# V of two prompt tiles as whole blocks against weight matrices made on chip

**Profiler page.** The page is one execution under the profiler, slowest core; times in us unless marked ns, Lnnn a source line. Parts: engine busy times, 40 slices in busy tenths (PEclk is TensorE's granted clock), DMA queues, the critical chain, the costliest instruction groups (busy, mean ns, idle before and its releaser), DMA issues.

```text
span 1959.1 us, 18953 instructions
## 1 busy us (share of the span) xinstructions
PE 1551.5 (79%) x6535; PEld 620.6 (32%) x6535; DVE 1240.8 (63%) x3197; ACT 271.9 (14%) x650; POOL 1230.6 (63%) x1302
## 2 busy tenths in 40 slices
PE   7997869977789868896878767778997766666677
PEld 4573435632243622242343512124454000000010
DVE  1489876599765776367744788975458954544420
ACT  2321212101131011011211001021111000000000
POOL 0125575666777665567776676774676777677773
PEclk9999889987899989898988977887898676666679
DMA  8869999999999999999999999999899999999998
GB/s 308 290 237 396 364 409 409 386 409 391 410 409 410 409 405 410 410 377 410 409 387 409 409 409 409 402 398 392 338 409 409 409 409 409 410 410 409 409 409 320
DMA packets 219744, 765.32 MB, mean 391 GB/s; under 512 B 26592, under 2 KB 34336, under 8 KB 218624
## 3 DMA queue, kind: packets, MB, share of 16 engines
q0 software_dynamic: 186608, 686.24, 88.4%
q1 hardware_dynamic: 30640, 74.94, 10.2%
q10 hardware_dynamic: 2400, 2.92, 0.4%
HBM read 756.81 MB, written 7.19 MB: 390 GB/s over the span
## 4 chain that ended last, share of the span: by engine, by line
PE 30%; DMA 29%; DVE 21%; POOL 13%; issue 6%; ACT 2%; SPq 0%; DVEq 0%; POOLq 0%; ACTq 0%
DMA rows<-in_v,pair_idx 22%; PE acc L1088 9%; DVE rows L1822 8%; POOL rows L718 7%; POOL rows L708 6%; DMA rows<-in_u,eidx 5%; PE F L765 4%; PE F L1017 3%; PE F L979 3%; PE F L940 2%; DVE work L1701 1%; DVE work L1709 1%; PE F L895 1%; DVE work L1703 1%; DVE work L1761 1%
## 5 line engine op out<-in xcount | busy, mean ns | idle before, releaser
L1088 PE MATMUL acc<-rows,spread_w 128*32 128x512 f32 x2560 | 778.3, 742 | 305.1 <-DMA rows<-in_v,pair_idx 304.3
L1822 DVE CUSTOM_DVE_ANT_0 rows<-rows,xps 128x1024 f32<-128x1024 f32 x640 | 763.2, 1218 | 398.2 <-DMA rows<-in_u,eidx 396.0
L708 POOL DMA_INDIRECT rows<-in_u,eidx x640 | 606.7, 948 | 330.3 <-issue 159.3
L718 POOL DMA_INDIRECT rows<-in_v,pair_idx x640 | 612.6, 957 | 295.5 <-issue 155.5
L1088 PEld LDWEIGHTS acc<-rows,spread_w 128*32 128x32 f32 x2560 | 112.6, 119 | 860.7 <-DMA rows<-in_v,pair_idx 705.5
L1017 PE MATMUL F<-work,wblk 128*128 128x128 f32 x640 | 81.7, 284 | 13.5 <-DMA wblk<-in_w_q 11.4
L1017 PEld LDWEIGHTS F<-work,wblk 128*128 128x128 f32 x640 | 76.2, 197 | 30.1 <-issue 16.5
L765 PE MATMUL F<-wblk,work 128*128 128x512 f32 (+1 forms) x192 | 81.8, 574 | 2.7 <-ACT work L1216 2.7
L979 PE MATMUL F<-w_o_all,work 128*128 128x512 f32 x160 | 76.2, 625 | 4.5 <-ACT work L1325 2.5
L765 PE MATMUL F<-wblk,keys_all 128*128 128x512 f32 (+1 forms) x96 | 48.4, 589 | 15.7 <-ACT work L1216 14.2
L1017 PEld LDWEIGHTS F<-work,w_q_kept 128*128 128x128 f32 x480 | 56.9, 198 | 10.9 <-issue 10.1
(11 more groups left out here) (276 smaller groups left out, 1435.6 us busy)
## 6 DMA issues: line engine op xcount, KB each, us to landing
wblk<-in_w_in SPq DMA_DIRECT2D x40, 512.0 KB, 6.8
wblk<-in_w_q SPq DMA_DIRECT2D x40, 512.0 KB, 7.8
rows<-in_u,eidx POOLq DMA_INDIRECT x640, 11.2
rows<-in_v,pair_idx POOLq DMA_INDIRECT x640, 11.4
rows<-in_w_in POOLq DMA_DIRECT2D x4, 2048.0 KB, 12.7
rows<-in_w_q POOLq DMA_DIRECT2D x10, 512.0 KB, 13.6
w_o_all<-in_w_o SPq DMA_DIRECT2D x8, 512.0 KB, 7.6
w_q_kept<-in_w_q SPq DMA_DIRECT2D x6, 512.0 KB, 12.7
```

Of the source, the lines that this page charges most:

```text
L708: nc.gpsimd.indirect_dma_start(row_slot[u_place(n) % SLOTS], None, a["u"], bass.IndirectOffsetOnAxis(eidx[:, t % 2, pick:pick + 1], 0)).th ...
L718: nc.gpsimd.indirect_dma_start(row_slot[v_place(n) % SLOTS], None, a["v"], bass.IndirectOffsetOnAxis(pair_idx[:, t % 2, item:item + 1], 0) ...
L1088: last = mm(acc[lo:lo + ROPE, 512 * c:512 * c + 512], spread_w[:, g % 2, at:at + ROPE], row_slot[v_place(q) % SLOTS][:, 512 * c:512 * c + ...
L1822: v.tensor_tensor_reduce(row_slot[at % SLOTS], row_slot[at % SLOTS], xps[:, :], 1.0, 0.0, ALU.mult, ALU.add, dots[:, g % 2, k:k + 1]).then ...
```

**Timings so far.**

| what | before |
|---|---|
| median of 3 runs (range) | 1959.09 us (1958.73 to 1962.38) |
| profiled execution, span | 1959.1 us |
| moved by DMA, mean rate | 765.32 MB, 391 GB/s |
| PE busy | 1551.5 us (79%) |
| DVE busy | 1240.8 us (63%) |
| POOL busy | 1230.6 us (63%) |
| ACT busy | 271.9 us (14%) |
| chain that ended last | PE 30%, DMA 29%, DVE 21%, POOL 13% |

**Reference program.**

```python
def one_block(xb):
    q = (xb @ w_q).reshape(blk, PEER_HEADS, 2, PEER_DK // 2)
    s = jnp.einsum('thpd,hpnd->thpn', q, sub_keys)
    top_s, top_i = lax.top_k(s, PEER_TOPK)
    ...
    cand_idx = top_i[:, :, 0, :, None] * PEER_N_KEYS + top_i[:, :, 1, None, :]
    ...
    g = jax.nn.softmax(best_s.astype(jnp.float32), axis=-1).astype(xb.dtype)
    u = jnp.take(u_tab, expert, axis=0)
    a = jax.nn.gelu(jnp.einsum('td,thkd->thk', xb, u), approximate=False) * g
    v = jnp.take(v_tab, expert, axis=0)
    return jnp.einsum('thk,thkd->td', a, v)
```

**Modification.** Tiles 0 and 1 take their V rows as before. Tiles 2 and 3 gather none: for each token a matrix of 128x128 weights (block of V, row in the block) is made on PE as the product of two one-hot matrices that DVE writes from the picks, ACT copies it to SBUF, and then each of the 128 blocks of 128 consecutive V rows is loaded once and multiplied with the weights of both tiles. The sample tile gathers V rows by token, and DVE adds each, times its weight, to a sum in PSUM. The order of the ring is now a list: 224 units beside the attention steps, with 192 V sets; then units, one-hot quads of four tokens and the other 64 V sets; then the last units, 128 sample sets and the 128 blocks mixed. The weights of the blocks lie over buffers of the attention steps. The sums after the output projection of tiles 1, 2 and 3 go to DRAM and come back through a slot. Five blocks of w_q are kept in SBUF in place of six, so one more is loaded for each tile after the first.

```diff
+PAIR_TILES = 2
+DENSE = (2, 3)
+Y_ORDER = (0, 1, 4, 2, 3)
+EIDX_OF = (0, 1, 0, 1, 2)
...
-Q_KEPT = 6
+Q_KEPT = 5
 HELD = min(SLOTS, HP - Q_KEPT)
...
-ENDS = (24, 66, 132, 195, 257)
+ENDS = (24, 60, 117, 171, 224)
+FRONT = ENDS[-1]
+V0_FROM, V0_END = 24, 134
+V1_FROM, V1_FRONT = 140, 64
+V_SETS = PAIR_TILES * PICKS
+QUADS = P // 4
+OH = 6
+LAST_BLOCKS = 4
 EARLY = ((("keys", 2), ("keys", 3), ("keys", 3), ("pairs", 1), ("best", 2), ("best", 3), ("places", 1), ("picks", 1), ("gates", 1))
          + tuple(("project", b) for b in range(4, IN_BLOCKS - 2)))
...
+def late_steps():
+
+    out = [("weights", WEIGHED_LATE), ("prep", 0), ("weigh", WEIGHED_LATE)]
+    number, q = FRONT, PICKS + V1_FRONT
+    for k in range(QUADS // 2):
+        out += [("unit", number), ("quad", 2 * k), ("add", q), ("unit", number + 1), ("quad", 2 * k + 1), ("add", q + 1)]
+        number, q = number + 2, q + 2
+    out += [("unit", number), ("unit", number + 1), ("prep", 1)]
+    number += 2
+    for k in range(QUADS // 2, QUADS):
+        out += [("unit", number), ("quad", 2 * k), ("add", q), ("quad", 2 * k + 1), ("add", q + 1)]
+        number, q = number + 1, q + 2
...
+    out += [("squares", 1), ("init", 0)]
+    gathers = []
+    for n in range(number, UNITS * TILES):
+        gathers += [("unit", n), None]
+    gathers += [("gelu_last", 0), ("gated_last", 0), ("finish", 1)]
+    gathers += [("item", p) for p in range(PICKS)]
+    blocks, ahead = 0, len(gathers) - 8
+    for i, one in enumerate(gathers):
+        if one:
+            out.append(one)
+        while blocks < KEYS - LAST_BLOCKS and (blocks + 1) * ahead <= (i + 1) * KEYS:
+            out.append(("block", blocks))
+            blocks += 1
+        if blocks == KEYS - LAST_BLOCKS and (KEYS - 1) * ahead <= (i + 1) * KEYS:
+            out.append(("blocks", 0))
+            blocks = KEYS
+    return out
...
+def ring():
+
+    out = []
+    for number in range(FRONT):
+        sets = [("v", q) for q in sets_at(number)]
+        if sets and sets[0] == ("v", PICKS):
+            out.append(("h", 1))
+        out += [("u", DOTS * number)] + sets[:1] + [("u", DOTS * number + 1)] + sets[1:]
+    for step, i in late_steps():
+        if step == "unit":
+            out += [("u", DOTS * i), ("u", DOTS * i + 1)]
+        elif step == "add":
+            out.append(("v", i))
+        elif step == "init":
+            out += [("h", 2), ("h", 3)]
+        elif step == "block":
+            out.append(("d", i))
+        elif step == "blocks":
+            out += [("d", n) for n in range(KEYS - LAST_BLOCKS, KEYS)]
+        elif step == "item":
+            out.append(("x", i))
+    return out
+
+
+RING = ring()
+PLACE = {entry: place for place, entry in enumerate(RING)}
...
+        WEIGHTS = KEYS * P
+        dense = [arena[:, WEIGHTS * j:WEIGHTS * j + WEIGHTS].rearrange("p (i n) -> p i n", i=KEYS) for j in range(2)]
+        picks_t = [arena[:, 2 * WEIGHTS + 384 * j:2 * WEIGHTS + 384 * j + 384].rearrange("p (c n) -> p c n", c=3)
+                   for j in range(2)]
+        oh_at = 2 * WEIGHTS + 768
+        assert oh_at + OH * 2 * KEYS <= begins[12]
+        one_hot = arena[:, oh_at:oh_at + OH * 2 * KEYS].rearrange("p (s c n) -> p s c n", s=OH, c=2)
+        iota = gap
...
+                    if 1 <= t < SAMPLE and hp == ring_first(t) + WB:
+                        sp.wait_ge(h_ok, 2 * t + 2)
+                        sp.dma_start(h_d[t - 1], hbuf[:, :]).then_inc(h_saved, 16)
...
+            for place, (kind, n) in enumerate(RING):
+                if kind == "u":
+                    gather_u(place, n)
+                elif kind == "v":
+                    gather_v(place, n)
+                elif kind == "x":
+                    gather_x(place, n)
+                elif kind == "h":
+                    pool.wait_ge(h_saved, 16 * n)
+                    wait_slot(place)
+                    pool.dma_start(row_slot[place % SLOTS], h_d[n - 1]).then_inc(row_in[place % SLOTS], 16)
+                else:
+                    wait_slot(place)
+                    pool.dma_start(row_slot[place % SLOTS], a["v"][KEYS * n:KEYS * n + KEYS, :]
+                                   ).then_inc(row_in[place % SLOTS], 16)
...
+                    pe.wait_ge(row_in[PLACE["h", t] % SLOTS], row_count(PLACE["h", t]))
+                    h = slot_of("h", t)
...
+            def dense_quad(c):
+
+                bank = f4(c % 3)
+                if c >= 3:
+                    pe.wait_ge(ev_dense, c - 2)
+                elif c == 2:
+                    pe.wait_ge(spread_ok, WEIGHED_LATE + 1)
+                for i in range(4):
+                    n = 4 * c + i
+                    pe.wait_ge(oh_ok, n + 1)
+                    mm(bank[:, i, :], one_hot[:, n % OH, 1, :], one_hot[:, n % OH, 0, :], start=True, stop=True
+                       ).then_inc(mm_dense, 1)
...
+            def first_dense():
+
+                pe.wait_ge(ev_dense, 2 * QUADS)
+                pe.wait_ge(ev_split, 2)
+                for j in range(2):
+                    place = PLACE["h", DENSE[j]]
+                    pe.wait_ge(row_in[place % SLOTS], row_count(place))
+                    for half in range(2):
+                        last = mm(F[2 * j + half][:, :], ident[:, :], row_slot[place % SLOTS][:, 512 * half:512 * half + 512],
+                                  start=True, stop=False, skip_group_check=True)
+                    last.then_inc(h_used, 1)
+
+            def add_block(n, j):
+
+                place = PLACE["d", n]
+                pe.wait_ge(row_in[place % SLOTS], row_count(place))
+                for half in range(2):
+                    last = mm(F[2 * j + half][:, :], dense[j][:, n, :], row_slot[place % SLOTS][:, 512 * half:512 * half + 512],
+                              start=False, stop=(n == KEYS - 1), skip_group_check=True)
+                return last
...
+            def dense_copy(c):
+
+                j, at = divmod(c, QUADS)
...
+                act.wait_ge(mm_dense, 4 * c + 4)
+                copy(dense[j][:, :, 4 * at:4 * at + 4], f4(c % 3).rearrange("p t i -> p i t")).then_inc(ev_dense, 1)
...
+            def split_picks(j):
+
+                t = DENSE[j]
+                picked = eidx[:, EIDX_OF[t], :]
+                dve.wait_ge(gated_ok, (j + 1) * PICKS // GROUP)
+                v.tensor_scalar(split[0].bitcast(U32), picked, 7, None, ALU.logical_shift_right)
+                link(v.tensor_scalar(split[1].bitcast(U32), picked, KEYS - 1, None, ALU.bitwise_and))
+                v.tensor_copy(split[2], split[0].bitcast(U32))
+                v.tensor_copy(split[3], split[1].bitcast(U32)).then_inc(eidx_f_ok, 1)
...
+            def dense_quad(c):
+
+                j, at = divmod(c, QUADS)
+                if at == 0:
+                    dve.wait_ge(ev_split, j + 1)
+                if c == 0:
+                    dve.wait_ge(gap_in, 32)
+                    dve.wait_ge(wblk_used, ring_base(TILES))
+                for i in range(4):
+                    n = 4 * c + i
+                    tok = 4 * at + i
+                    if n >= OH:
+                        dve.wait_ge(mm_dense, n - OH + 1)
+                    v.tensor_scalar(one_hot[:, n % OH, 0, :], iota, picks_t[j][:, 1, tok:tok + 1],
+                                    picks_t[j][:, 0, tok:tok + 1], ALU.is_equal, ALU.mult)
+                    v.tensor_scalar(one_hot[:, n % OH, 1, :], iota, picks_t[j][:, 2, tok:tok + 1], None, ALU.is_equal
+                                    ).then_inc(oh_ok, 1)
+
+            def item(p):
+
+                place = PLACE["x", p]
+                if p % GROUP == 0:
+                    dve.wait_ge(gated_ok, (2 * PICKS + p) // GROUP + 1)
+                dve.wait_ge(row_in[place % SLOTS], row_count(place))
+                if p == 0:
+                    dve.wait_ge(y_done, 2 * PAIR_TILES)
+                else:
+                    dve.wait_ge(dot_ok, TILES * PICKS + p)
+                v.scalar_tensor_tensor(acc[:, :], row_slot[place % SLOTS], dots[:, SAMPLE, p:p + 1],
+                                       acc[:, :] if p else hbuf[:, :], ALU.mult, ALU.add).then_inc(dot_ok, 1)
```

More of the change, by code:

```diff
@@ L81 @@
 WEIGHED_AT = {0: {("project", 17): 0},
[L82 to L86, removed]
+              1: {("attend", 4): 1, ("gates", 1): 2},
+              2: {("query", 3): 3, ("project", 19): 4},
+              3: {("w_o", 1): 5},
+              4: {("w_o", 0): 6}}
+WEIGHED_LATE = 7
 def ring_first(t):
@@ L187, in group_at, with sets_before @@
     return g - 1 if at == 0 and 1 <= g <= NGROUPS else None
[L190 to L203, removed]
+def sets_before(number):
+    if number <= V0_END:
+        return max(0, round(PICKS * (number - V0_FROM) / (V0_END - V0_FROM)))
+    return PICKS + max(0, round(V1_FRONT * (number - V1_FROM) / (FRONT - V1_FROM)))
@@ L228, in chunk_of @@
     return chunks(t)[len(chunks(t)) - PARTS + part]
+TURNED_CHUNKS = sum(len(chunks(t)) for t in range(PAIR_TILES))
 def log_decay():
```

(167 more changed lines are left out.)

228 lines of the change are left out of this document (131 added, 97 removed).

**Effect.** Change in run time: +3.0%.

The changed kernel takes 2018.18 us (median of 4 runs, 2011.71 to 2020.26) against 1960.74 us of the kernel before (4 runs, 1958.73 to 1962.66): a ratio of 1.0296, 95% interval 1.0273 to 1.0319, so 3% slower. The forecast was 1,925 us and faster; 2018 lies above its range.

The account below looks back on a forecast made before the run. The prediction took DMA queues to bound the kernel before, with work moving to DVE and PE: front 1,175, middle 285, last stretch 480 and end 15 sum to 1,955, less 30 at the seams: 1,925 us, range 1,860 to 1,990.

Parts of the forecast that it names:

- the front: All projections and attention, with 448 U and 192 V sets: forecast to need about 1,175 us.
- the middle: Stretch of 100 U sets, 64 V sets and two residuals: DVE the limit, some 285 us with the two turnovers.
- the last stretch: 92 U sets, 128 sample sets, 128 blocks: transfers 446 us, PE 490 us; about 480 us with the clock raised.
- the 105 us: In the front, added above 1,070 us of DVE work for waits for PE and ACT, giving about 1,175 us.
- The rival: DVE waits for PE and ACT as often as before: front 1,240 us, end near 1,990; slower in all 0.21.
- The seams: Two borders between the three stretches: 14 slots fill at each while the stretch before computes; 30 us taken off.

**Why the prediction was wrong.**

**The main cause.** The change takes 340 row sets (gathers of 128 rows) out of the front, where the attention steps run (514 of U and 466 of V before, 448 and 192 after), 128 of them for good and the rest moved behind it. At 1.28 us a set (524,288 bytes at 409 GB/s) that is 436 us of transfers, but the front became only 240 us shorter (1,562 to 1,322 us): it stopped being bound by transfers on the way, and DMA fell from 400 to 334 GB/s in it. Behind the front 514 sets stand in place of 300. The 214 more cost 274 us of transfers at that price. In the middle, where the one-hot matrices are made, DVE needs 31 us more than the transfers do (244 against 213); the last stretch took 6 us less than its price (440 against 446). So what stands behind the front takes 697 us in place of 397: 300 us were paid for 240, and the kernel takes 2018 us in place of 1961.

**What holds the front.** Not bytes: with half of the bytes of every U gather left out the front was 18 us shorter. Not one engine's retrieval work: with half of every dot product left out it was 61 us shorter (DVE had 225 us less to do), without the V sets on PE 57 us. It is the attention and projection steps, which wait for each other on PE, ACT and DVE: with the V sets, 31 of 32 columns of each dot product and three quarters of the U bytes left out together, the front still took 1,088 of 1,326 us, with DMA at 121 GB/s and DVE waiting 461 us for PE and ACT. The dot products and V sets stand in the same engine lists between these steps and add the other 238 us. In the kernel before nearly all this lay beneath the transfers: half of each dot product left out took 17 us off it, and 82 us off the changed kernel.

**The step that failed: the front at 1,175 us, by its waits.** The forecast set two sums side by side, 1,120 us of transfers and 1,070 us of DVE work, and gave 105 us above the latter for waits. DVE's work was sized well: 849 us after the first 200, against 870 forecast. The waits were not: 211 us for PE and ACT and 46 us for U rows, 257 in all. The trace of the kernel before speaks against the 105 us: in its front after the first 200 us (1,362 us) DVE works 949 us and waits 158 us for PE and ACT and 238 us for U rows. Fewer transfers take away the last of these, and nothing in the forecast says why the 158 us should shrink. Without the 238 us and with 66 dot products fewer (75 us at 1.14 us each), 1,049 us are left, a front of 1,249 us; the forecast lay 74 us below that. Measured was 1,322 us: 192 of the 238 us came back, DVE's work shrank by 100 us, and the waits for PE and ACT grew by 53 us, together 239 of the 240 us.

**The rival was the right one, and priced too low.** The forecast named it: DVE, in order, waits for PE and ACT as often as before, the front 1,240 us, the end near 1,990. That is what happened, with more waiting than before (211 us in place of 158). The whole outcome "slower" got a chance of 0.21. That the rival's end lies only 28 us below the measured time is in part luck: its front was 82 us too short, but the forecast's middle and last stretch, which it shared, were 81 us too long.

**The middle: right limit, size 41 us too high.** For the stretch with the 512 one-hot matrices and 100 dot products the forecast had DVE as the limit (285 us); it took 244 us with DVE busy for 240. With half of each dot product left out the middle took 213.5 us, which is what its transfers need. The price was wrong because the recorded durations of DVE instructions overlap. A timeline of DVE in the changed kernel (start, duration):

```profile
1400.41 0.34 DVE L2074 TENSOR_SCALAR arena<-arena 128x128 f32<-128x128 f32 x1
1400.67 0.27 DVE L2076 TENSOR_SCALAR arena<-arena 128x128 f32<-128x128 f32 x1
1400.86 0.33 DVE L2074 TENSOR_SCALAR arena<-arena 128x128 f32<-128x128 f32 x1
...
1402.11 0.28 DVE L2076 TENSOR_SCALAR arena<-arena 128x128 f32<-128x128 f32 x1
1402.30 1.21 DVE L2106 CUSTOM_DVE_ANT_0 rows<-rows,xps 128x1024 f32<-128x1024 f32 x1
1403.44 0.08 DVE L2106 DVE_READ_ACCUMULATOR2_ANT dots<- 128x1 f32 x1
1403.44 1.21 DVE L2106 CUSTOM_DVE_ANT_0 rows<-rows,xps 128x1024 f32<-128x1024 f32 x1
```

One dot product starts 1.14 us after the other, though 1.21 and 0.08 us are recorded for each; a pair of one-hot matrices follows the other after 0.45 us (1400.41 to 1400.86), though 0.34 and 0.27 are recorded. 100 x 1.14 + 256 x 0.45 = 229 us, near the 240 measured; the forecast added durations and got 276. The Trainium skill, Perfetto Trace Analysis, section "DVE / Act Engine Instruction", says that the reported end of such an instruction is the moment at which its writes are acknowledged; the trace fits this, the next instruction starts 0.07 us before that end (1403.44 against 1403.51).

**The last stretch: 440 us, forecast 480.** It holds 512 products with whole V blocks beside 348 row sets. The price of a PE instruction (476 to 488 ns) was taken from short groups, busy time over count: in the kernel before eight such instructions in one group took 3.6 to 4.8 us, 450 to 600 ns each. In one row of 1,024 without a gap, at the full clock, it is 429 ns. The forecast's other limit, transfers of 446 us, nearly equals it: with half of the block products left out PE was busy 266 us and the stretch took 440 us all the same, at 405 GB/s. So the products, 21% of the chain, are not why the kernel is slower.

**The seams.** The forecast took off 30 us because slots fill ahead while the stretch before still computes. That saves nothing where transfers are not the limit: DVE is busy 240 of the middle's 244 us, PE all 440 of the last stretch.

**What stays open.** Whether another spread of the dot products over the steps, or separate slots for U and V, would shorten the front was not tried; nor what the sixth kept block of w_q was worth (PE waited 21 us for w_q blocks in the front, 11 us before). Nor is it shown why the waits for PE and ACT grew by 53 us. The granted clock of TensorE fell from 0.87 to 0.81 in the front, but PE's work there other than V sets grew only from 589 to 602 us.

**What to carry to other kernels.**

When transfers leave a stretch that they bind, look first at the engine that will hold it next: as long as its other waits do not shrink, it gives back no more than its waits for these transfers and its own work that goes away. Here these were 238 and 100 us, the bytes moved out were worth 436 us, and 240 came back. Work that is hidden beneath transfers loses its cover when the transfers are moved to another stretch, and in that other stretch they cost again (here 274 of the 300 us). The largest line of the chain need not be the cost: where two limits of a stretch end together, taking one away gives nothing.

**What the runs showed of the hardware.**

TensorE's clock followed what was left for it to do: with the 192 V sets taken out of the changed kernel's front (217 us of busy time, 39 us for the small products in their place) the granted clock there fell from 0.81 to 0.74 of full speed, a mean between its two levels of 1.2 and 2.4 GHz, and PE's other work grew from 602 to 650 us (819.6 - 217.4 against 689.0 - 38.8), which may be part of why the front gained only 57 us. The Trainium skill, TensorE: Matmul & The Clock Gate, section "What's actually happening", says that the throttled state is the default and activity releases it; the trace agrees: in the last stretch, without a gap between products, the granted clock was 1.00.

A one-hot matrix written with two pointer scalars (compare, then multiply by the weight) takes 353 ns on DVE by its record, one that only compares 292 ns, both 128x128; from start to start it is 0.26 and 0.19 us. The form with the second scalar is the dearer one. So the sum of recorded durations overstates what DVE needs for a row of short instructions.
